# A dense value side for four expert tiles, with gates scattered into a table, in a transformer step with product-key experts

### Which function is being tuned?

```python
def block(xb):                                  # peer, one block of 128 rows
    q = (xb @ w_q).reshape(B, PEER_HEADS, 2, PEER_DK // 2)
    s1 = jnp.einsum('bhd,hkd->bhk', q[:, :, 0], keys1)
    s2 = jnp.einsum('bhd,hkd->bhk', q[:, :, 1], keys2)
    v1, i1 = lax.top_k(s1, PEER_TOPK)
    v2, i2 = lax.top_k(s2, PEER_TOPK)
    cand = (v1[..., :, None] + v2[..., None, :]).reshape(B, PEER_HEADS, PEER_TOPK * PEER_TOPK)
    cidx = (i1[..., :, None] * PEER_NKEYS + i2[..., None, :]).reshape(B, PEER_HEADS, PEER_TOPK * PEER_TOPK)
    top, pos = lax.top_k(cand, PEER_TOPK)
    idx = jnp.take_along_axis(cidx, pos, axis=-1)
    g = jax.nn.softmax(top, axis=-1)
    act = jax.nn.gelu(jnp.einsum('bd,bhkd->bhk', xb, u[idx]), approximate=False)
    return jnp.einsum('bhk,bhkd->bd', g * act, v[idx])     # u, v: (16384, 1024) float32
```

### What was edited?

- The tabled tiles become 3 to 6, the last gathered tile is the last prompt tile, and the steps end at 448: all steps gather both u and v rows.
- In the attention, GpSimd fills a table of gates in DRAM (16,384 experts x 512 rows) with zeros.
- After routing, each of 32 heads of the tabled tiles scatters its gates into that table, 16 indirect transfers of 128 single numbers, added to what is there.
- The u sweep lies in steps 150 to 320. All scores are stored. In the second half of each block the lower part is subtracted by VectorE from the turned rows in PSUM, no longer by TensorE and ScalarE.
- A second sweep, steps 320 to 448, reads scores and gates back in groups of 4 blocks, makes weights (GELU times gate), splits them and each block of v in upper and lower parts, and multiplies them into the eight PSUM banks of four tiles, in three products.
- Picking of scores, diagonals and column sums are gone.

```diff
-SHORT = 3
-TABLED = range(SHORT + 1, NE + 1)
+SHORT = 2
+GATHERED = (0, 1, SHORT, NE)
+TABLED = range(SHORT + 1, NE)
...
-TABLE_UNITS, TABLE_STEPS = 2 * NK + 1, (150, 390)
-PICK_STEPS = {t: (398, 444) if t == FIRST_TABLED else (tile_start(t - 1) + 4, tile_start(t) - 2) for t in TABLED}
+TABLE_UNITS, TABLE_STEPS = 2 * NK + 1, (150, 320)
+SWEEP_UNITS, SWEEP_STEPS = NK, (320, 448)
 LANE_ROUTES = 11
-ROUTE_SPANS = ((3, 28, 16, 16), (4, LANE_ROUTES, 28, 144), (LANE_ROUTES, NH * (FIRST_TABLED + 2), 144, 392)) + tuple(
-    (NH * t, NH * (t + 1), tile_start(t - 2) + 12, tile_start(t - 1) - 4) for t in TABLED[2:])
+ROUTE_SPANS = ((3, 28, 16, 16), (4, LANE_ROUTES, 28, 144), (LANE_ROUTES, LAST_PLACED, 144, 299), (LAST_PLACED, HEADS, 300, 368))
+PLACE_STEPS = 4
...
     def gpsimd(pool, tail):
+        def place_gate(R, j):
+            i = R - FIRST_PLACED
+            landed, h = s_landed[i % len(TABLED)], i // len(TABLED)
+            if j == 0:
+                pool.wait_ge(s_done, S0 + R + 1)
+                pool.wait_ge(s_gate, S0 + R + 1)
+                if h:
+                    pool.wait_ge(landed, 16 * TOPK * h)
+            pool.indirect_dma_start(gates_by_place, bass.IndirectOffsetOnAxis(ap=B.place[:, i, j:j + 1], axis=0),
+                                    B.gate[:, i, j:j + 1], None, compute_op=ALU.add).then_inc(landed, 16)
...
+            for R in range(FIRST_PLACED, LAST_PLACED):
+                ready = route_step(R, TOPK - 1) + EXP_LAG + 1
+                for j in spread(ready, ready + PLACE_STEPS, TOPK, n):
+                    place_gate(R, j)
...
     def tensor(pe):
                 products(b, range(6, 8))
-                if b + 1 < NK:
-                    less_upper(b + 1, 1)
                 yield
+        def sweep(b):
...
+            uppers, lowers = B.wh[q % GROUP_RING], B.wl[q % GROUP_RING]
+            vh, vl = (part[b % 2][:].rearrange("p k i -> p (k i)") for part in (B.uh, B.ul))
+            for k, bank in enumerate(swept_banks):
...
+                mine = slice(k * P, (k + 1) * P)
+                for n, (w, rows) in enumerate(((uppers, vh), (uppers, vl), (lowers, vh))):
+                    for h in range(2):
+                        ins = pe.matmul(bank[:, h, :], w[:, i, mine], rows[:, h * BANK:(h + 1) * BANK],
+                                        start=(b == 0 and n == 0), stop=(b == NK - 1 and n == 2))
...
     def vector(dve):
+        def lower_half(b):
...
+            dve.tensor_tensor(B.ul[b % 2][:, 4:8, :], pH[:, 1, :].rearrange("p (k i) -> p k i", i=P), B.uh[b % 2][:, 4:8, :].bitcast(F32), ALU.subtract).then_inc(s_ul.sem, 1)
+        def weigh(q):
...
+            dve.tensor_tensor(swept_gates(q), swept_scores(q), swept_gates(q), ALU.mult).then_inc(s_weighed.sem, 1)
+        def lower_weights(q):
...
+            dve.tensor_tensor(B.wl[q % GROUP_RING][:], swept_gates(q), B.wh[q % GROUP_RING][:].bitcast(F32), ALU.subtract).then_inc(s_wl.sem, 1)
+        def lower_values(b):
...
+            dve.tensor_tensor(B.ul[b % 2][:].rearrange("p k i -> p (k i)"), B.u[(NK + b) % TABLE_RING][:],
+                              B.uh[b % 2][:].rearrange("p k i -> p (k i)").bitcast(F32), ALU.subtract).then_inc(s_vl.sem, 1)
```

More of the change, by code:

```diff
@@ L1174, in _ @@
             def _(pool):
+                zeros = late.keysT[:].rearrange("p h k -> p (h k)")
+                pool.memset(zeros, 0.0).then_inc(s_zeros, 1)
+                pool.wait_ge(s_zeros, S0 + 1)
                 for u in units:
+                    if u.n % ZERO_EVERY == 0 and u.n // ZERO_EVERY < GROUPS:
+                        q = u.n // ZERO_EVERY
+                        pool.dma_start(scr["gates"][:, q * GROUP_BLOCKS:(q + 1) * GROUP_BLOCKS, :].rearrange("p b t -> p (b t)"), zeros).then_inc(s_cleared, 16)
                     if u.by_pool:
@@ L1375, in head_of, with rows_before, placed_head, side_of @@
         return n // TOPK, n % TOPK
-    if n < GATHER_END:
+    if n < LAST_START:
         return NH * SHORT + (n - SHORT_START) // (TOPK // 2), n % (TOPK // 2)
-    n += TILE_STEPS // 2
-    return n // TOPK, n % TOPK
+    return NH * NE + (n - LAST_START) // TOPK, n % TOPK
 def prompt_tile(t):
     return t if t < SHORT else t - 1
[L1387 to L1426, removed]
+def rows_before(n):
+    return n - AHEAD_ROWS
+def placed_head(R):
+    return R in range(FIRST_PLACED, LAST_PLACED)
+def side_of(R):
+    i = R - FIRST_PLACED
+    return NH * (FIRST_TABLED + i % len(TABLED)) + i // len(TABLED) if placed_head(R) else R
 def kept(R):
-    return R if R < NH * SHORT else R - NH
-def head_end(R):
-    return next(n for n in reversed(range(STEPS)) if head_of(n)[0] == R) + 1
+    return R if R < NH * SHORT else R - NH * (len(TABLED) + 1)
 def spread(first, end, count, n):
@@ L1505, in __init__ @@
         self.uh, self.ul = ([sb(f"u_T_{n}{b}", [P, KC, P], F32R) for b in range(2)] for n in ("upper", "lower"))
+        with Lent(nc, "right") as swept:
+            self.scores, self.gates = [swept.sb("table_scores1", group)], [swept.sb("table_gates1", group)]
+        with Lent(nc, "right") as swept:
+            self.wh, self.wl = ([swept.sb(f"table_weights_{n}1", group, F32R)] for n in ("upper", "lower"))
         self.hh = sb("h_T_upper", [P, KC, TABLE_COLS], F32R)
-        self.kept = sb("second_scores_kept", [P, NK, KEPT_TOKENS[1]])
@@ L1508, in __init__ @@
[L1508 to L1511, removed]
-        self.twin_idx, self.twin_g = sb("twin_idx", [P, NH, TOPK // 2], U32), sb("twin_gate", [P, NH, TOPK // 2])
[L1513 to L1525, removed]
+        with Lent(nc, "right") as last:
+            self.x2 = [last.sb(f"table_x2_{k}", [P, D]) for k in range(T)]
@@ new lines, in __init__ @@
+        self.stage = [sb(f"scores_out{b}", group) for b in range(2)]
+        self.place, self.gate = sb("place", [P, T * NH, TOPK], U32), sb("gate", [P, T * NH, TOPK])
+        self.twin_idx, self.twin_g = sb("twin_idx", [P, NH, TOPK // 2], U32), sb("twin_gate", [P, NH, TOPK // 2])
+        self.token = sb("token", [P, T, TOPK], U32)
+        self.expert = sb("expert", [P, TOPK], U32)
+        sb("unused", [P, 2800])
+        with Lent(nc, "right") as swept:
+            self.scores.append(swept.sb("table_scores2", group))
+            self.gates.append(swept.sb("table_gates2", group))
@@ L1528 @@
+        with Lent(nc, "right") as swept:
+            for n, parts in (("upper", self.wh), ("lower", self.wl)):
+                parts.append(swept.sb(f"table_weights_{n}2", group, F32R))
+        self.hl = sb("h_T_lower", [P, KC, TABLE_COLS], F32R)
+        self.u = [sb(f"block{b}", [P, D]) for b in range(TABLE_RING)]
+        self.minus = sb("minus_identity", [P, P], F32R)
 class OpeningBuffers:
@@ L1559, in __init__ @@
         with Lent(nc, None) as scored:
-            self.first_kept = scored.sb("late_first_scores_kept", [P, NK, KEPT_TOKENS[0]])
+            first = [scored.sb(f"late_first_{n}", [P, GROUP_BLOCKS, TABLE_COLS]) for n in ("scores", "gates")]
+        with Lent(nc, None) as scored:
+            first += [scored.sb(f"late_first_weights_{n}", [P, GROUP_BLOCKS, TABLE_COLS], F32R) for n in ("upper", "lower")]
         self.h2, self.h2T, self.keysT = sb("h2", [P, D]), sb("h2_T", [P, KC, P]), sb("keys_T", [P, 2 * NH, NK])
@@ L1591, in __init__ @@
             self.table = TableBuffers(nc, lent)
+        for parts, part in zip((self.table.scores, self.table.gates, self.table.wh, self.table.wl), first):
+            parts.insert(0, part)
         half = NH // 2 * 2 * NK
@@ L2458, in experts @@
     s_xnew, s_x2out, s_h2out, s_hTout, s_h2in, s_hin = (after() for _ in range(6))
-    s_x2in, s_scout, s_side, s_sout, s_sin = ([after(), after()] for _ in range(5))
+    s_x2in, s_scout, s_side, s_sout = ([after(), after()] for _ in range(4))
     s_uin = [after() for _ in range(TABLE_RING)]
@@ L2462, in experts @@
     s_uturn, s_uh, s_less, s_ul, s_block, s_stage = (after() for _ in range(6))
-    s_keys, s_spread, s_skept, s_hot, s_pick, s_fpick, s_fold, s_tgelu, s_twt = (after() for _ in range(9))
+    s_landed = p.sems("gates_landed", len(TABLED), start=0)
+    s_groupin = [after() for _ in range(GROUP_RING)]
+    s_vh, s_vl, s_act, s_weighed, s_wh, s_wl, s_swept = (after() for _ in range(7))
+    s_tiles, s_total, s_residual, s_fold = (after() for _ in range(4))
     x_p = io["x_prompt"][0].rearrange("(t p) d -> t p d", p=P)[1:]
@@ L2491, in idx_of @@
             return L.idx[:, R % HEADS_AHEAD, :]
-        return L.idx_kept[:, kept(R) % HEADS_KEPT, :]
+        if placed_head(R):
+            return B.place[:, R - FIRST_PLACED, :]
+        return L.idx_kept[:, kept(R), :]
     def gate_of(R):
@@ new lines, in store_scores, with load_group @@
+        def store_scores(q):
+            sp.wait_ge(s_stage.sem, s_stage.start + GROUP_BLOCKS * (q + 1))
+            sp.dma_start(scr["scores"][q].rearrange("p b t -> p (b t)"), B.stage[q % 2][:].rearrange("p b t -> p (b t)")).then_inc(s_sout[q % 2].sem, 16)
+        def load_group(q):
```

(133 more changed lines are left out.)

466 lines of the change are left out of this document (170 added, 296 removed).

### What does the profiler show before the change?

The page is one execution under the profiler, slowest core; times in us unless marked ns, Lnnn a source line. Parts: engine busy times, 40 slices in busy tenths (PEclk is TensorE's granted clock), DMA queues, the critical chain, the costliest instruction groups (busy, mean ns, idle before and its releaser), DMA issues.

```text
span 3576.6 us, 46348 instructions
## 1 busy us (share of the span) xinstructions
PE 3325.1 (93%) x13366; PEld 2181.3 (61%) x13366; DVE 2879.7 (81%) x6788; ACT 1526.5 (43%) x3463; POOL 2081.5 (58%) x1831
## 2 busy tenths in 40 slices
PE   8999899989999997999799999999978799999987
PEld 7787555444443545676588888788854355555622
DVE  4599664277887977999999999998987798997765
ACT  5335585122442222233355555555543244444432
POOL 6221134055655655777767666676676666666675
PEclk9999999999999998999899999999998999999999
DMA  6415664699999999999999999999999999999999
GB/s 217 134 49 144 142 182 139 202 373 321 367 340 385 353 364 373 396 386 396 405 395 402 395 390 394 408 394 395 389 380 412 385 411 409 411 387 409 376 409 371
DMA packets 437897, 1215.03 MB, mean 340 GB/s; under 512 B 65202, under 2 KB 148310, under 8 KB 436751
## 3 DMA queue, kind: packets, MB, share of 16 engines
q0 software_dynamic: 239616, 872.52, 62.6%
q1 hardware_dynamic: 171738, 304.01, 24.6%
q10 hardware_dynamic: 26293, 35.54, 2.9%
HBM read 1124.32 MB, written 87.60 MB: 339 GB/s over the span
## 4 chain that ended last, share of the span: by engine, by line
PE 54%; DMA 14%; DVE 5%; issue 4%; POOL 3%; ACT 2%; SPq 0%; ACTq 0%; DVEq 0%; POOLq 0%
PE open_q_and_scores_ps L2833 17%; PE open_sums_ps L1942 8%; PE open_rows_ps L2917 5%; PE open_h_T_ps L1956 4%; DMA late_v_rows<-in_peer_v,late_kept_idx 4%; PE open_q_and_scores_ps L2891 4%; PE open_h_T_ps L2811 3%; DMA late_v_rows<-in_peer_v,table_twin_idx 3%; DMA late_u_rows<-in_peer_v,late_kept_idx 2%; PE open_h_T_ps L2742 2%; PE open_q_and_scores_ps L2764 2%; PE open_h_T_ps L2817 2%; PE open_sums_ps L2917 2%; DMA scr_side<-late_side_stage 2%; POOL late_v_rows L2691 1%
## 5 line engine op out<-in xcount | busy, mean ns | idle before, releaser
L2691 POOL DMA_INDIRECT late_v_rows<-in_peer_v,late_kept_idx x573 | 551.7, 963 | 214.7 <-issue 135.2
L2678 POOL DMA_INDIRECT late_u_rows<-in_peer_u,late_kept_idx x320 | 481.3, 1504 | 256.8 <-DVE late_dots L3296 203.8
L3296 DVE CUSTOM_DVE_ANT_0 late_u_rows<-late_u_rows,open_rows_ps 128x1024 f32<-128x1024 f32 x432 | 521.2, 1208 | 13.3 <-DMA late_u_rows<-in_peer_u,late_expert_idx 8.4
L3331 DVE SCALAR_TENSOR_TENSOR late_x<-late_v_rows,late_weights,late_x 128x1024 f32<-128x1024 f32 x368 | 470.8, 1279 | 10.0 <-DMA late_v_rows<-in_peer_v,late_expert_idx 6.8
L2833 PE MATMUL open_q_and_scores_ps<-table_h_T_upper,table_u_T_upper 128*128 128x512 f32 x1024 | 423.6, 414 | 0.0
L2833 PE MATMUL open_q_and_scores_ps<-table_h_T_lower,table_u_T_upper 128*128 128x512 f32 x1024 | 402.2, 393 | 0.0
L2833 PE MATMUL open_q_and_scores_ps<-table_h_T_upper,table_u_T_lower 128*128 128x512 f32 x1024 | 401.0, 392 | 0.0
L2691 POOL DMA_INDIRECT late_u_rows<-in_peer_v,late_kept_idx x259 | 244.3, 943 | 118.1 <-issue 37.9
L1855 POOL DMA_INDIRECT open_u_rows<-in_peer_u,late_expert_idx x115 | 157.6, 1370 | 253.4 <-DVE late_dots L2289 129.3
L2917 PE MATMUL open_sums_ps<-late_v_rows,table_diag 128*128 128x512 f32 (+1 forms) x382 | 199.7, 638 | 63.1 <-DMA late_v_rows<-in_peer_v,table_twin_idx 34.3
L3041 ACT ACTIVATE table_u_T_upper<-open_h_T_ps 128x512 fp32r<-128x512 f32 x256 | 152.4, 595 | 206.3 <-PE open_h_T_ps L2811 206.3
(11 more groups left out here) (478 smaller groups left out, 7906.9 us busy)
## 6 DMA issues: line engine op xcount, KB each, us to landing
table_u_block<-in_peer_u SPq DMA_DIRECT2D x128, 512.0 KB, 7.0
scr_scores<-table_scores SPq DMA_DIRECT2D x32, 896.0 KB, 12.6
open_weight_columns<-in_w_in SPq DMA_DIRECT2D x64, 256.0 KB, 5.9
table_second_scores<-scr_scores SPq DMA_DIRECT2D x4, 4096.0 KB, 15.9
front_w_raw<-in_w_in SPq DMA_DIRECT2D x48, 256.0 KB, 5.2
table_first_scores<-scr_scores SPq DMA_DIRECT2D x3, 4096.0 KB, 16.7
scr_m<-open_gated SPq DMA_DIRECT2D x42, 256.0 KB, 6.1
late_v_rows<-in_peer_v,late_kept_idx POOLq DMA_INDIRECT x573, 9.4
```

The costliest lines, as they stand in the source:

```text
L2678: pool.indirect_dma_start(u[k % U_RING][:], None, io["peer_u"][0], bass.IndirectOffsetOnAxis(ap=rows_of(n), axis=0)).then_inc(s_u[k % U_RI ...
L2691: pool.indirect_dma_start(slot[:], None, io["peer_v"][0], bass.IndirectOffsetOnAxis(ap=rows_of(m), axis=0)).then_inc(arrived, 16)
L3296: dve.tensor_tensor_reduce(u[k % U_RING][:], u[k % U_RING][:], h2_rows, 1.0, 0.0, ALU.mult, ALU.add, dots[:, n % COLS:n % COLS + 1]).then_ ...
L3331: dve.scalar_tensor_tensor(rows[:], slot[:], weight_of(m), rows[:], ALU.mult, ALU.add).then_inc(s_vsum, 1)
```

### How fast was the old version?

| what | value |
|---|---|
| timed runs: median, lowest, highest | 3692.24, 3680.2, 3701.3 us |
| profiled execution, span from first to last instruction | 3576.6 us |
| its mean granted TensorE clock | 0.972 |
| busy: TensorE, VectorE, ScalarE, GpSimd | 3325.1, 2879.7, 1526.5, 2081.5 us |
| 1900 to 2100 us: TensorE, VectorE, ScalarE, GpSimd | 197.68, 182.35, 107.49, 133.52 us of 200 |
| the same stretch: moved by DMA | 393 GB/s |
| 2900 to 3100 us: TensorE, VectorE, ScalarE, GpSimd | 188.01, 185.37, 91.62, 126.17 us of 200 |
| the same stretch: moved by DMA | 410 GB/s |

### What was predicted before the run?

From the u sweep on, TensorE and the gathers share the bound, with GpSimd's scatters slowing the sweep: 1760 + 1145 + 740 + 30 = 3675 us. The forecast was 3770 us, range 3510 to 3900.

### What happened to the run time?

The edit cost 18.4% of the run time.

The changed kernel takes 4378.18 us (4370.99 to 4381.36), the kernel before 3696.77 us (3680.2 to 3706.95): 1.184 times the time of before, 95% interval 1.180 to 1.188, or 681 us more. The profiled execution of before, with its span of 3576.6 us, was itself about 100 us shorter than any timed run of it. For the changed kernel, the span and the run time of one execution agree within 2 us (4369.2 and 4370.99 us), and so they do for before in a later run (3699.2 and 3701.0 us, at a mean granted TensorE clock of 0.96 against 0.972 in the trace). So sums over the two traces come out at 793 us instead of 681, and the document up to the prediction is wrong where it puts those 115.6 us down to the launch.

A forecast was written before the change was run, and what follows sets the result against it.

The forecast's parts named there:

- The direction and the mechanism: Whole kernel: slower by over 0.5% (chance 0.62), as 512 scatters crowd GpSimd's u sweep steps and other engines follow.
- The prediction's second thought: Transfer queues in the u sweep: scattering 65,536 single numbers also loads queues already full; no size given.
- the size of a scatter: GpSimd in the u sweep: one scatter costs what a value gather costs, 0.96 us, at 4.65 a step.
- The way to the other side: U sweep: scatters hold GpSimd at most half a gather's time, TensorE keeps 870 us; kernel about 3500 us; faster 0.32.
- 110 steps there and 840 us: U sweep steps with scatters: about 7.6 us of GpSimd each with gaps, about 840 us instead of 560.
- the 1145: Whole u sweep: about 840 us for steps with scatters and about 305 us for the other 60.
- The value side: Behind the u sweep: 3072 products of 0.23 us, 707 us, taken as 740, plus 30 us for the end.
- TensorE's gain in the u sweep: U sweep: one 0.23 us subtraction fewer per block on TensorE, 6.8 x 128 = 870 us against 895 before.
- The part ahead: Everything up to the first product of the u sweep: 1760 us, as in the trace of before.
- The size of the forecast: Whole kernel: parts sum to 3675 us against a span of 3577; predicted time 3770 us, range 3510 to 3900.

### Why was the prediction wrong?

**The main cause of the measured outcome** is the placing of gates: 512 indirect scatters, and the waits ahead of them, in GpSimd's program, which also fetches the rows that VectorE, ScalarE and so TensorE go by. With both left out, the kernel took 3512.9 us, 182 us less than before beside it (3694.8 us); with them it took 4378.2 us. Left out alone, the scatters gave 619 us, and the waits left out too gave another 246. So the dense value side by itself left room for a gain, and putting the gates into the table cost 865 us. (The kernel without placing leaves out the expert values of four tiles; it shows the room, not a finished gain.)

**The direction and the mechanism were right.** The prediction had said that scatters would crowd GpSimd's steps in the u sweep (the dense scores), and that every engine would be held to that pace. With each scatter replaced by a fill that holds GpSimd about as long and transfers nothing, the kernel still took 4294.7 us, and 63 of the 84 us to 4378 are the fill's shorter time on GpSimd. The prediction's second thought, that single numbers load the transfer queues, is worth some 20 us at most.

**The step that failed first was the size of a scatter.** It was taken at 0.96 us, the length of a value gather, with 0.7 us of gaps a step. Measured were 1.6 us on average and 0.30 us between any two: four of them with the two gathers of a step fill 10.1 us, where 7.6 us had been reckoned for 4.65 of them. The addition is what makes one long: as plain writes they took 1.00 us on average, and the kernel 4164.1 us. The 0.96 us would have been about right for these. The way to the other side that the prediction named, a scatter at half a gather's length because it moves four bytes, is refuted.

**The second failure was a wait that was left out of the sum.** GpSimd asks for rows some steps ahead of their use. For the gate of a head it must wait until VectorE has worked through the rows just asked for, because VectorE's program has the gate behind them. So the rows fetched ahead are used up, and then VectorE stands idle until new ones come: GpSimd stood still for 10.8 us in one such place of the changed kernel, and for 16.1 us in one of the kernel without scatters. Putting the scatters 10 steps later in GpSimd's program took 209 us off (4169.5 us) with the same work done.

Between the first scatter and the last the changed kernel issues the gathers of 109 steps in 1452 us. The prediction had 110 steps there and 840 us:

| GpSimd's time in one of these steps | forecast | measured |
|---|---|---|
| scatters | 4.46 us | 7.52 us |
| the two gathers | 2.46 us | 1.99 us |
| gaps between instructions | 0.7 us | 1.95 us |
| standing still ahead of a head's scatters | none | 1.86 us |
| together | 7.6 us | 13.32 us |

That is 612 of the 666 us by which the u sweep, 1811 us, exceeded the 1145 that had been forecast.

**The value side was right.** For the dense sweep of values behind the u sweep 740 us had been forecast, from 707 us of products, and 30 for the end. Measured were 726 us from the sweep's first product to its last and 19 to the end of the kernel, 749 us in all, against 922 before.

**TensorE's gain in the u sweep was wrong in sign.** Leaving one subtraction of 0.23 us per block to VectorE was to bring the sweep to 870 us. Without placing it took 941 us, and with the subtraction back on TensorE 890 us; the whole kernel became 52 us faster by that (3512.9 to 3461.3 us). With the subtraction on VectorE, which was busy 181 of 200 us with its rows and the routing, TensorE waited 18.5 us in all for VectorE's lower halves and 49 us for ScalarE's parts; with its own 6 us. That the waits for ScalarE follow from VectorE's lateness is likely, but not shown. This is a second cost of the change, shown with the placing gone; how much of it lies behind the placing in the changed kernel was not tried.

**The part ahead was not as in the trace of before.** The prediction took its 1760 us over; in the changed kernel the first product of the u sweep starts 49 us later. About 10 us of it are there by the start of the late steps; in the attention, where the zeros are now stored, transfers went from 141 to 283 GB/s (380 to 610 us). The other 40 us lie in the steps ahead of the u sweep, and their cause stays open. As the traced execution of before was about 120 us shorter than its timed runs, it is not shown how much of the 49 us is due to the change.

**The size of the forecast held an offset that did not show.** The forecast, 3770 us, lies 95 us above the sum of its parts, 3675 us, and the prediction doesn't say why; the 115.6 us between before's trace and its timed runs are the likely source. Runs of the changed kernel are 2 us longer than their spans. And the 3500 us that the prediction named for cheap scatters lie close to the 3512.9 us measured without placing, but by luck: its parts came to 3400 us, and the missing 100 us were in the part ahead (53 us) and the u sweep (71 us), less 21 us in the value side.

**The rules beside it.** The Trainium skill, in "Perfetto Trace Analysis", section "DMA Instruction — SWDGE (GPSIMD)", says that the recorded end of a transfer issued by GpSimd is the writing of its last descriptor, not the end of the move. The traces agree: in the kernel before, a value gather took GpSimd 0.96 us on average and its rows landed 9.4 us after the issue (median), and a plain scatter of 128 x 4 bytes took as long as a gather of 128 x 4096 bytes (0.97 us in the median, and in single rows of the gather). The Trainium skill, in "DMA: Bandwidth & Descriptors", section "Anatomy of one DMA — SWDGE (gpsimd) path", calls descriptor generation small and says that many can be emitted before their cost shows. Here 512 transfers at 1.6 us plus 0.30 us filled two thirds of the 1452 us in which they lie, and the measurement decides.

### What carries over to other kernels?

Price an indirect transfer by the time that it holds the engine that issues it, with the gap behind it, and add it up per step with all else that this engine issues: here 128 four-byte pieces were as dear as 128 whole rows (0.97 us), and adding ones dearer (1.56 us). An engine that fetches ahead must not wait in its own program for a result that another engine makes only behind its work on what was just fetched; put such work at least as many steps back as the fetching runs ahead (10 steps were enough here). Before moving work off the busiest engine, look at how late the other comes to it in its program, not only at its free time.

### What was not expected of the hardware?

An indirect scatter with addition held GpSimd for 1.56 us (median), the same scatter as a plain write for 0.97 us: adding costs 0.59 us of GpSimd's time per 128 numbers. The additions cost little in the queues: in the stretch of the scatters the DMA engines were busy for 0.51 to 0.54 of the time. With the fill in place of the scatters they were at 0.40 (2500 to 2900 us), and the kernel got only 84 us faster, 63 of them by the fill's shorter time on GpSimd.
